# A two-layer hybrid decoder step: c and w_mod sent ahead of the constants, the second x squared early, the first gates projected by the front

## The diff under test

SyncE sends c and five pieces of w_mod first, and then two of the constants and the masks; the masks land in the buffer of q and k and no longer in a w_mod buffer, so the wait for their cast goes. The other constants go out on ScalarE's queue behind the small parameters. Silu of c comes first on ScalarE and the padding of c first on VectorE; TensorE waits for the constants only ahead of the fifth piece of w_mod. The columns of gb and gc are the fourth piece of w_in instead of the last. On ScalarE the square of the second x stands directly behind the copy of r and k, and the decays behind the copy of g0; on VectorE the scaling of the second x stands ahead of the token shift. On TensorE g0 is projected ahead of the front. Both layers run the changed entry; the constants and c matter only in layer 0. The rest is naming and layout (three masks side by side, semaphores).

```diff
-              ("win", C_XC, 256), ("win", C_Q, 512), ("win", C_GA, 512), ("win", C_GB, 512))
+              ("win_gb", C_GB, 512), ("win", C_XC, 256), ("win", C_Q, 512), ("win", C_GA, 512))
...
 # SyncE
-            for name, rows in (("ident", [slice(0, P)]), ("ones", [slice(0, P)]), ("reset", [slice(0, P)]),
-                               ("ms", half), ("mst", half), ("mit", half)):
...
-                    sp.dma_start(cst[r, o:o + width], d["cst"][r, c:c + width]).then_inc(L["const"], 16)
-            sp.dma_start(cT[:, :, :], d["cT"]).then_inc(L["const"], 16)
-            sp.dma_start(RB[:, 0:384], d["masks"]).then_inc(L["const"], 16)
+            sp.dma_start(cT[:, :, :], d["cT"]).then_inc(L["c_in"], 16)
...
             for q in range(NWM - 1):
                 load_w_mod(0, q)
+            sp.dma_start(cst[:, 0:2 * P], d["cst"][:, 0:2 * P]).then_inc(L["const"], 16)
+            sp.dma_start(qk[:, 0:384], d["masks"]).then_inc(L["const"], 16)
...
-                    sp.wait_ge(L["cast"], 2)
...
 # TensorE
-                pe.wait_ge(L["const"], 176)
...
+                    if l == 0 and q == 4:
+                        pe.wait_ge(L["const"], 32)
...
-                front(l * NT)
-                pe.wait_ge(L["win"], (l + 1) * 64)
+                pe.wait_ge(L["win_gb"], (l + 1) * 16)
                 pe.wait_ge(s["rk_out"], DONE(l * NT))
                 for j in range(4):
                     last = channels(G0[:, P * j:P * j + P], hT[:, :, 0, :], C_GB + P * j, P)
                 last.then_inc(L["g0_mm"], 1)
+                front(l * NT)
+                pe.wait_ge(L["win"], (l + 1) * 48)
                 pe.wait_ge(L["g0_out"], l + 1)
...
 # ScalarE
+            act.wait_ge(L["c_in"], 16)
+            A(cT[:, :, :], cT[:, :, :], ACT.Silu).then_inc(L["silu_c"], 1)
             load_small(0)
-            act.wait_ge(L["const"], 176)
-            A(cT[:, :, :], cT[:, :, :], ACT.Silu).then_inc(L["silu_c"], 1)
...
+            act.wait_ge(L["const"], 32)
...
-                for step in (copy_rk, copy_wka, copy_v, low_rank, decays):
+                copy_rk(l * NT)
+                x_square(l * NT + 1, hT[:, :, 1, :])
+                for step in (copy_wka, copy_v, low_rank):
                     step(l * NT)
-                x_square(l * NT + 1, hT[:, :, 1, :])
                 act.wait_ge(L["g0_mm"], l + 1)
                 A(stBC[:, 0], G0[:, :].rearrange("p (c t) -> p c t", c=4), ACT.Copy).then_inc(L["g0_out"], 1)
+                decays(l * NT)
...
 # VectorE
-            dve.wait_ge(L["const"], 176)
+            dve.sem_inc(L["layer_end"], 1)
+            pad(0)
+            dve.wait_ge(L["const"], 32)
...
+                x_mean(l * NT + 1)
                 token_shift(l * NT)
                 operands(l * NT)
-                x_mean(l * NT + 1)
```

More of the change, by code:

```diff
@@ L69 @@
 CST = {}
-for _name, _n in (("ident", 128), ("ones", 128), ("reset", 256), ("ms", 64), ("mst", 64), ("mit", 64)):
+for _name, _n in (("ident", 128), ("ones", 128), ("reset", 256), ("mst", 64), ("ms", 64), ("mit", 64)):
     CST[_name] = (sum(n for _, n in CST.values()), _n)
@@ L266, in program @@
         L = {k: sem("l_" + k) for k in (
-            "const", "prm", "win", "win_rk", "win_wka", "win_v", "wout", "wmod0", "wmod1", "wmod2", "wmod3", "wmod4", "wmod5", "mod_mm", "modT_mm", "row_mm", "row_out", "silu_c", "mod_out", "gpc", "gp_mm", "g0_mm", "g0_out",
+            "const", "prm", "win", "win_rk", "win_wka", "win_v", "win_gb", "wout", "wmod0", "wmod1", "wmod2", "wmod3", "wmod4", "wmod5", "mod_mm", "modT_mm", "row_mm", "row_out", "silu_c", "mod_out", "gpc", "gp_mm", "g0_mm", "g0_out",
             "gp_out", "sp1", "sp2", "sp3", "cleared", "settled", "padded", "cast", "state", "x_in", "rope_in", "xr_in", "y_out",
-            "dve_t", "dve_w", "dve_x", "pool_t", "pool_x", "pool_w", "act_t", "dve_l", "zeros", "layer_end", "dve_d")}
+            "dve_t", "c_in", "dve_x", "pool_t", "pool_x", "pool_w", "act_t", "dve_l", "zeros", "layer_end", "dve_d")}
         at = [0]
@@ L346, in _ @@
             sp.sem_inc(L["state"], 16)
-            for name, rows in (("ident", [slice(0, P)]), ("ones", [slice(0, P)]), ("reset", [slice(0, P)]),
-                               ("ms", half), ("mst", half), ("mit", half)):
-                o, width = CST[name]
-                for i, r in enumerate(rows):
-                    c = CST_IN[name] + i * width
-                    sp.dma_start(cst[r, o:o + width], d["cst"][r, c:c + width]).then_inc(L["const"], 16)
-            sp.dma_start(cT[:, :, :], d["cT"]).then_inc(L["const"], 16)
-            sp.dma_start(RB[:, 0:384], d["masks"]).then_inc(L["const"], 16)
+            sp.dma_start(cT[:, :, :], d["cT"]).then_inc(L["c_in"], 16)
             def load_w_mod(l, q):
@@ L927, in load_small @@
                     act.dma_start(gxs[half[1 - i], :], d["prm"][l, r, o:o + width]).then_inc(L["prm"], 16)
+            act.wait_ge(L["c_in"], 16)
+            A(cT[:, :, :], cT[:, :, :], ACT.Silu).then_inc(L["silu_c"], 1)
             load_small(0)
-            act.wait_ge(L["const"], 176)
-            A(cT[:, :, :], cT[:, :, :], ACT.Silu).then_inc(L["silu_c"], 1)
-            A(mkprev[:, :, :], RB[:, 0:256].rearrange("p (a b) -> p a b", a=2), ACT.Copy).then_inc(L["cast"], 1)
-            A(mk[:, P:2 * P], RB[:, 256:384], ACT.Copy).then_inc(L["cast"], 1)
+            o, c = CST["reset"][0], CST_IN["reset"]
+            act.dma_start(cst[:, o:o + 2 * P], d["cst"][:, c:c + 2 * P]).then_inc(L["prm"], 16)
+            o, c = CST["mst"][0], CST_IN["mst"]
+            for i, r in enumerate(half):
+                blocks = d["cst"][r, c:c + 3 * P].rearrange("p (w c) -> p w c", w=3)[:, :, CH * i:CH * i + CH]
+                act.dma_start(cst[r, o:o + 3 * CH].rearrange("p (w c) -> p w c", w=3), blocks).then_inc(L["prm"], 16)
+            act.wait_ge(L["const"], 32)
+            A(mkprev[:, :, :], qk[:, 0:256].rearrange("p (a b) -> p a b", a=2), ACT.Copy).then_inc(L["cast"], 1)
+            A(mk[:, P:2 * P], qk[:, 256:384], ACT.Copy).then_inc(L["cast"], 1)
             for l in range(DEPTH):
@@ L1262, in _, with pad @@
             cp, red, rcp, ms = nc.vector.tensor_copy, nc.vector.tensor_reduce, nc.vector.reciprocal, nc.vector.memset
-            dve.wait_ge(L["const"], 176)
+            ll = Link(dve, L["dve_l"], DVE_L)
+            def pad(l):
+                ll.start(l)
+                dve.wait_ge(L["silu_c"], 1)
+                ll(ms(cpad, 0.0))
+                cp(cpad[:, :, 0:1 + B], cT[:, :, :]).then_inc(L["padded"], 1)
+            dve.sem_inc(L["layer_end"], 1)
+            pad(0)
+            dve.wait_ge(L["const"], 32)
             red(fold[:, :], ident.rearrange("p (j b) -> p b j", j=4), AX_X, ALU.add)
@@ L1273, in _ @@
             front = Link(dve, L["dve_x"], DVE_X)
-            ll = Link(dve, L["dve_l"], DVE_L)
             dl = Link(dve, L["dve_d"], DVE_D)
-            dve.sem_inc(L["layer_end"], 1)
             for l in range(DEPTH):
[L1278 to L1282, removed]
+                if l > 0:
+                    pad(l)
                 dve.wait_ge(L["state"], l * 96 + 16)
@@ L1293, in _ @@
                 dve.wait_ge(L["zeros"], l + 1)
-                dve.wait_ge(L["prm"], (l + 1) * 144)
+                dve.wait_ge(L["prm"], (l + 1) * 144 + 48)
                 lam = par("lam")
@@ L1422, in tile @@
                     o = CST["mst"][0]
-                    mask = cst[upper, o:o + 2 * CH].rearrange("p (w c) -> p w c", w=2)
+                    mask = cst[upper, o:o + 3 * CH].rearrange("p (w c) -> p w c", w=3)[:, 0::2]
                     for r, m in zip(half, gram):
@@ L1474, in maxima @@
                     def maxima(j, c, ma, mb):
-                        dve.sem_inc(L["dve_w"], 1)
+                        dve.sem_inc(L["settled"], 1)
                         for g, m in ((0, ma), (1, mb)):
```

## What the kernel has to compute

```python
def hybrid_layer(x, c, ...):                  # twice, on 2048 prompt rows and 8 sample rows
    mod = silu(c) @ w_mod + b_mod             # (1024) -> (3072)
    shift_m, scale_m, gate_m = split(mod, 3)
    h = rmsnorm(x, norm_pre) * (1 + scale_m) + shift_m
    qa, ka, va, ga, pb, gb, xc, gc = split(h @ w_in)          # 2880 columns
    ya = sliding_window_attention(rope(qa), rope(ka), va, sinks) * silu(ga)
    yb = rwkv7_time_mix(pb, ...) * silu(gb)   # token shift, low-rank decay, delta rule
    yc = rglru(conv4(xc), ...) * silu(gc)     # gated linear recurrence
    y = concat(ya, yb, yc) @ w_out
    return x + gate_m * rmsnorm(y, norm_post)
```

## Baseline

| what | us |
|---|---|
| median of 3 runs | 2907.37 (2906.48 to 2909.62) |
| profiled execution: time, span | 2903.72, 2901.9 |
| TensorE busy (matmul) | 2757.8 (95% of the span) |
| layer 0: first w_mod matmul, last w_mod landed | 13.27, 46.21 |
| layer 0: r/k projection starts, v copied out | 56.23, 76.64 |
| layer 0: front, g0 projection, first transposes of the loop | 80.19, 83.31, 92.90 |
| layer 1: front, g0 projection, first transposes of the loop | 1527.83, 1530.96, 1540.36 |

### Profiler output for the unedited kernel

How to read it: one execution, slowest core, us unless ns; L and a number is a source line. 1 busy time by engine, 2 the same in 40 slices (tenths; PEclk the granted TensorE clock), 3 DMA queues, 4 the chain that set the end, 5 groups by cost and what they waited for, 6 DMA issues and landing times.

```text
span 2901.9 us, 63519 instructions
## 1 busy us (share of the span) xinstructions
PE 2757.8 (95%) x25044; PEld 2016.0 (69%) x25044; DVE 1720.0 (59%) x4641; ACT 1338.5 (46%) x3128; POOL 255.2 (9%) x357
## 2 busy tenths in 40 slices
PE   6999999999999999997769999999999999999976
PEld 5777777777777777775457777777777777777753
DVE  1666666666666666665416666665666666666654
ACT  1545444544554444443215544445445554444432
POOL 0010111101101011100001000111011100011000
PEclk8999999999999999999769999999999999999997
DMA  9200000000000000000660000000000000000001
GB/s 341 97 16 24 23 24 23 9 24 24 24 24 17 23 24 23 16 9 22 206 243 16 19 22 23 24 23 17 16 24 24 24 20 21 24 23 16 16 19 33
DMA packets 55176, 119.18 MB, mean 41 GB/s; under 512 B 15312, under 2 KB 27216, under 8 KB 54608
## 3 DMA queue, kind: packets, MB, share of 16 engines
q1 hardware_dynamic: 52912, 114.28, 11.5%
q10 hardware_dynamic: 1952, 0.48, 0.1%
HBM read 96.34 MB, written 18.41 MB: 40 GB/s over the span
## 4 chain that ended last, share of the span: by engine, by line
PE 91%; DVE 4%; DMA 2%; issue 1%; ACT 1%; SPq 0%; POOL 0%; DVEq 0%; POOLq 0%; ACTq 0%
PE G L468 17%; PE G L576 16%; PE M L792 15%; PE G L463 8%; PE M L463 5%; PE M L625 5%; PE M L459 4%; PE M L638 3%; PE G L693 2%; PE G L474 2%; DMA RB<-in_w_mod 2%; PE M L604 1%; PE M L674 1%; PE G L459 1%; DVE Q L1441 1%
## 5 line engine op out<-in xcount | busy, mean ns | idle before, releaser
L468 PEld LDWEIGHTS G<-hT,w_in 128*128 128x128 f32 x4224 | 495.2, 194 | 21.9 <-issue 16.5
L468 PE MATMUL G<-hT,w_in 128*128 128x128 f32 x4224 | 507.1, 278 | 3.3 <-issue 3.3
L576 PE MATMUL G<-hT,w_in 128*128 128x256 f32 (+1 forms) x2048 | 497.1, 385 | 0.0
L792 PE MATMUL M<-w_out,yT 128*128 128x512 f32 x1024 | 452.8, 596 | 5.8 <-DVE yT L1579 5.8
L576 PEld LDWEIGHTS G<-hT,w_in 128*128 128x128 f32 x2048 | 360.4, 189 | 64.7 <-issue 12.3
L792 PEld LDWEIGHTS M<-w_out,yT 128*128 128x128 f32 x1024 | 193.4, 191 | 225.2 <-issue 223.7
L463 PE MATMUL G<-w_in,hT 128*128 128x512 f32 x512 | 244.4, 610 | 0.0
L1441 DVE TENSOR_TENSOR Q<-Q,M 64x256 f32<-64x256 f32 x320 | 133.8, 418 | 130.5 <-PE M L638 127.3
L625 PEld LDWEIGHTS M<-W 64*64 64x64 f32 x4608 | 147.7, 135 | 24.3 <-issue 24.3
L625 PE MATMUL M<-W 64*64 64x64 f32 x4608 | 162.7, 219 | 0.0
L1231 POOL TENSOR_TENSOR RA<-RA,small 128x1024 f32<-128x1024 f32 x32 | 60.6, 1895 | 1136.9 <-DVE small L1493 1136.9
(11 more groups left out here) (413 smaller groups left out, 4562.7 us busy)
## 6 DMA issues: line engine op xcount, KB each, us to landing
w_in<-in_w_in SPq DMA_DIRECT2D x8, 2048.0 KB, 15.1
RA<-in_w_mod SPq DMA_DIRECT2D x16, 512.0 KB, 6.9
W<-in_w_mod SPq DMA_DIRECT2D x16, 512.0 KB, 6.9
xa<-in_x_prompt SPq DMA_DIRECT2D x16, 512.0 KB, 3.7
w_out<-in_w_out SPq DMA_DIRECT2D x2, 4096.0 KB, 18.4
G<-in_x_prompt SPq DMA_DIRECT2D x16, 512.0 KB, 3.5
x_mid<-RA SPq DMA_DIRECT2D x16, 512.0 KB, 2.9
xa<-x_mid SPq DMA_DIRECT2D x16, 512.0 KB, 3.6
```

The source lines that it names most:

```text
L468: last = mm(out[0:width, :], Win[:, k, col:col + width], H[:, k, :], start=k == 0, stop=k == KC - 1)
L576: last = mm(out, Win[:, k, col:col + P], moving, start=k == 0, stop=k == KC - 1)
L792: last = mm(o[:, :], yT[:, k, :], Wout[:, k, 512 * h:512 * h + 512], start=k == 0, stop=k == KC - 1)
```

## Timing with the edit

Slower: a run takes 0.62% more time than it did.

| what | before | after |
|---|---|---|
| median of 4 runs each, us | 2906.93 (2905.53 to 2909.62) | 2925.39 (2924.14 to 2927.77) |
| ratio, 95% interval | | 1.0062 (1.0046 to 1.0078) |
| profiled execution: time, span, us | 2903.72, 2901.9 | 2924.14, 2922.3 |

A forecast was written before the change was run, and what follows sets the result against it. It took layer 0's entry as bound by one transfer queue ending with the second x: 2907.4 plus 11 lost in layer 0 minus 2.5 gained in layer 1, about 2916 us, range 2907 to 2923.

The forecast's parts named there:

- The main cause: Layer 0: ScalarE squares the second x before copying wka and v, so the first tile waits for the queue's end.
- The step that failed: Layer 0's entry: only c precedes w_mod, so the queue may end 3 to 5 us sooner; second x at 84.5 us.
- What stood behind the second x: Layer 0: square 1.25, wka copies 0.5, v 1.9, gates 9.5, transposes and low rank 1.9, then decays and scaling: 106.3 us.
- The decays hold up the scaling of the next hT: Layer 0: decays, 5.2 us, stand ahead of that scaling, 1.5 us; second transposes start at 106.3 us.
- nothing is won back: Layer 0: from the second transposes TensorE is busy without a break, so the 11 us lost stay lost.
- the loss of layer 0: Layer 0: second transposes of the loop start at 106.3 us against 95.16, 11 us lost.
- a gain of 2 to 3 us: Layer 1's entry: the projection fills the 3.98 us wait, the copy's wait goes, decays hold up scaling; gain 2 to 3.
- The way to the other side: Layer 0: second x lands before the first r/k copy, start stays 5 us earlier, both layers gain 2.5: 2897 us; faster 0.11.

## Afterwards

### Why the prediction was wrong in size, and right in direction and cause

The prediction was 2916 us, 9 us slower; the kernel took 2925.39, 18.5 us slower.

**The main cause is the one it named.** The change squares the second x on ScalarE before the first tile's low-rank inputs (wka) and v are copied out. In layer 0 that x is the last transfer of a queue that also brings w_mod, w_in and w_out, so ScalarE stood still for 24.35 us until 91.71, and TensorE for 18.68 behind it. With only the early square and scaling added to the kernel before, it took 2925.21 us, 17.5 more than before; with the square put back in the changed kernel, 7.6 less than the change (2917.75): the gram products of layer 0, the loop's first products of the keys, came 14.6 us sooner, but layer 1's entry lost 5.2, since there the square then followed the decays, which the change has put late.

**The step that failed: that the queue ends 3 to 5 us sooner, with the second x at 84.5 us.** It was squared at 91.71, 3.1 us later than before (88.63), which is 7.2 us off and most of the missing 9.4. The prediction went by when the first w_mod goes out (1.32 us instead of 7.19) and not by what lets the later ones go: w_mod has six buffers, a buffer comes free when TensorE has used it, TensorE waits for VectorE's first row copy, and that copy stands in VectorE's list behind a small computation on the layer's parameters (the softplus of lambda), which waits for their arrival. The change counts three constants with these parameters, and sends them last on ScalarE's queue, while w_mod is streaming on SyncE's: VectorE waited 6.19 us for them, the first row copy came at 28.11 instead of 22.23, and the queue fell to 185 and 189 GB/s between 23 and 37 us. With the three constants counted apart the row copy was back at 22.21, the second x was squared at 86.31, and the kernel took 2919.86 us, 5.5 less than the change. That wait is thus 5.4 of the 7.2 us; where the other 1.8 went was not followed.

The Trainium skill bears on this: its page "DMA: Bandwidth & Descriptors", in "Queues, rings and completion order", says that an SDMA engine takes the descriptors of a ring in order and alternates packets between the rings that have work. The trace agrees with the first half: the second x, issued at 71.55 us behind w_out, was there only at 91.71. The second half no run here shows by itself; the trace shows that the three constants, issued up to 10.78 us, released VectorE at 22.37.

**What stood behind the second x was sized well.** From its square to the loop's second transposes, those of the second half of that x, the prediction had 21.8 us (84.5 to 106.3); measured were 20.8 (91.71 to 112.48). The decays hold up the scaling of the next hT as it said: TensorE waited 4.86 us for it.

**That nothing is won back was right, but TensorE came back slower, too.** After that wait the same 16 matmuls took 3.56 us where 16 of them had taken 1.95 just before the wait; the granted clock of 106 to 114 us was 0.75, against 1.00 over 92 to 106 us before, where the same work ran. From the second transposes to the gram products it took 10.0 us instead of 8.0. These 2 us were not in the sum. With them and the later second x, the loss of layer 0 in the profile is 19.3 us instead of the 11 forecast.

**Layer 1: a gain of 2 to 3 us was forecast; 1.8 came.** From the second transposes of the first x to the gram products it took 47.4 us instead of 49.1, since the gates' projection fills the 3.98 us wait ahead of the front and the decays take part of it back. The w_mod stage ahead of it, which the change leaves alone in layer 1, took 37.5 us from its first matmul to that transpose instead of 36.4; in the four other edited kernels it took between 36.0 and 38.9, with the same groups of 16 matmuls at 0.64 us in some executions and at 1.08 in others. A gain of that size in layer 1 is therefore not seen in the total.

**The way to the other side did not come about.** The prediction's strongest way to a faster kernel was that the second x might land ahead of the first r/k copy (66.76 us); it landed 25 us after it.

**What stays open.** With the square and scaling put back and the three constants counted apart the kernel takes 2912.69 us, still 4.9 over the kernel before (2907.76 beside it), though layer 0's loop begins 0.9 us sooner. In its profile, 8.5 us over that of the kernel before, 3.0 us are in layer 1's entry, where the transposes wait for an x that is squared only after the late decays: that is a price of putting the square back, and the changed kernel does not pay it. Another 2.5 are in the w_mod stage of layer 1 (38.9 us against 36.4), which these edits leave alone, and about 3 come behind layer 1's entry; the cause of both is open. The gates' projection ahead of the front and the late decays were not tried by themselves.

### What to carry to other kernels

A step that needs a transfer must not stand, in an engine's own list, ahead of steps that do not need it, unless that transfer is early in every stage that runs the list: in the changed kernel the same two lines cost 14.6 us where the second x was last in the queue, and were worth 5.2 us where it was there in time and the step would otherwise have followed late decays. In the kernel before, where the decays stood early, they were worth nothing there (49.1 us with and without them). When a stream of weights is started sooner, follow what frees its buffers and not only its first issue; here TensorE began 7.2 us sooner, and one wait that counted three late constants with the parameters left the second x 3.1 us later than before. Count transfers that are needed at different times on different semaphores.

### What the runs showed of the hardware

TensorE came back slower from a short wait: after 4.86 us idle in layer 0, 16 matmuls of 128x128 took 3.56 us, against 1.95 just before the wait, at a mean granted clock of 0.75 over 106 to 114 us; after the same 4.86 us in layer 1 they took 3.31. With the square and scaling of the second x put back, after 11.01 us idle, 16 of them took 3.17 us.

Small transfers on a second queue were late beside a busy w_mod stream: the three constants of ScalarE's queue, issued between 8.88 and 10.78 us, released VectorE only at 22.37. The larger one (128 KB) took 7.7 us from issue to landing and the other two (48 KB each) 11.2 in the median; before, ahead of w_mod on SyncE's queue, the constants had taken 2.1 to 2.3. Whether the stream, the second queue or their small size made them late was not tested apart.
